# Attention of a hybrid layer stack: heads taken two at a time, output computed with channels on the partitions

### What does this kernel compute?

```python
HQ_B, HKV_B, DH_B = 8, 2, 64          # 8 query heads, 2 key/value heads of 64 channels
SEQ, CTX_LEN, WINDOW, BLK = 256, 256, 128, 128

# latent queries (token tiles 2, 3): 256 context keys and the latent keys within the window
s_loc = where(valid, q @ k_window * DH_B**-0.5, -inf)
s_ctx = q @ k_context * DH_B**-0.5
p = softmax(concat([s_loc, s_ctx, sink_of_head]))      # the sink column takes no value
yb = p_loc @ v_window + p_ctx @ v_context

# context queries (token tiles 0, 1): the 256 context keys and the sink; layer 0 only
yb_c = softmax(concat([q_c @ k_c * DH_B**-0.5, sink]))[..., :256] @ v_c

y = (sigmoid(gate_a) * (ya @ w_oa) + sigmoid(gate_b) * (yb @ w_ob)) @ w_o
```

### What was edited?

- Heads are taken in pairs (h, h+1), in the order 0, 4, 2, 6: 16 pairs in layer 0, 8 in layer 1. The two heads' scores are issued one behind the other, on rows 0 to 63 and 64 to 127 of the array, into two banks; two pairs are held, so scores take banks 0 to 3. The transposes have banks 4 and 5, once; the outputs banks 6 and 7.
- VectorE takes `den = 1 / (sum + sink term)` for each pair as soon as exp is done, and GpSimd multiplies the probabilities by it before they are transposed.
- ScalarE, not VectorE, copies the transposed probabilities from PSUM.
- The values are the stationary operand (64 columns), the transposed probabilities of two heads (256 columns) the moving one; key/value head 0 goes to columns 0 to 63 of the array and head 1 to columns 64 to 127. One such step (`quad`) serves four heads. The output has channels on partitions, so VectorE copies it straight to `ybT`, and the merge has the transposes of `orow` alone. `w_ob` is loaded in the matching order.
- Operands of the attention are placed anew in memory. `gsq` now shares memory with `zero_tile`, so VectorE waits in layer 0 for the store of zeros (`y_zeroed`) before it squares `orow`.

```diff
 # PE
+def quad(m):
+    pe.wait_ge(s["at_tev"], c0["at_tev"] + 2 * m + 2)
+    if m % 2 == 0 and j >= 2:
+        pe.wait_ge(s["at_y"], c0["at_y"] + j - 1)
+    for q in range(nk):
+        for g in range(GB):
+            mm = pe.matmul(bank[6 + j % 2][64 * g:64 * g + 64, 256 * (m % 2):256 * (m % 2) + 256],
+                           arow[:, q, A_V + g * DH:A_V + (g + 1) * DH],
+                           probT[:, m % 2, 2 * g:2 * g + 2, q * P:(q + 1) * P], start=q == 0, stop=q == nk - 1)
+    mm.then_inc(s["at_o"], 1)
...
-for n in range(len(units) + 2):
-    ...
-    pe.matmul(bank[n % 2][:, 0:keys], qT[rows, t, (h // 2) * P:(h // 2 + 1) * P], kt[rows, 0:keys], ...)
-    ...
-        mm = pe.transpose(bank[2 + m % 2][:, q * P:(q + 1) * P], prob[:, m % 2, q * P:(q + 1) * P], ident)
-    ...
-        mm = pe.matmul(bank[4 + j % 2][:, h * DH:(h + 1) * DH], probT[:, m % 2, q * P:(q + 1) * P],
-                       arow[:, q, A_V + (h // 4) * DH:A_V + (h // 4 + 1) * DH], start=q == 0, stop=q == nk - 1)
+for n in range(len(pairs) + 2):
+    if n < len(pairs):
+        if n >= 2:
+            pe.wait_ge(s["at_p"], c0["at_p"] + n - 1)
+        for o in range(2):
+            mm = pe.matmul(bank[2 * (n % 2) + o][:, 0:keys], qT[rows, t, (h // 2) * P:(h // 2 + 1) * P], kt[rows, 0:keys], ...)
+        mm.then_inc(s["at_s"], 1)
+    if 2 <= n < len(pairs) + 2:
+        m = n - 2
+        pe.wait_ge(s["at_n"], c0["at_n"] + m + 1)
+        if m:
+            pe.wait_ge(s["at_tev"], c0["at_tev"] + m)
+        for o in range(2):
+            for q in range(pairs[m][3] // P):
+                mm = pe.transpose(bank[4 + o][:, q * P:(q + 1) * P], prob[:, m % 2, o, q * P:(q + 1) * P], ident)
+        mm.then_inc(s["at_tr"], 1)
+    if n >= 4 and n % 2 == 0:
+        quad(n // 2 - 2)
+quad(len(pairs) // 2 - 1)
 # PE, merge: both waits come first, then the transposes of orow only
+pe.wait_ge(s["o_ya"], c0["o_ya"] + len(act_t))
+pe.wait_ge(s["at_y"], c0["at_y"] + len(act_t))
 # GpSimd
+for n, (j, t, h, keys, _) in enumerate(att_pairs(l)):
+    pool.wait_ge(s["at_den"], c0["at_den"] + n + 1)
+    p = prob[:, n % 2, :, 0:keys]
+    pool.tensor_tensor(p, p, den[:, t, h:h + 2].rearrange("p (h o) -> p h o", o=1).to_broadcast([P, 2, keys]),
+                       ALU.mult).then_inc(s["at_n"], 1)
 # ACT
+for n in range(len(pairs) + 2):
+    if n < len(pairs):
+        act.wait_ge(s["at_nm"], c0["at_nm"] + n + 1)
+        if n >= 2:
+            act.wait_ge(s["at_tr"], c0["at_tr"] + n - 1)
+        for o in range(2):
+            ... # exp of the sink, exp of the scores with their sum
+        last.then_inc(s["at_p"], 1)
+    if n >= 2:
+        m = n - 2
+        act.wait_ge(s["at_tr"], c0["at_tr"] + m + 1)
+        if u >= 2:
+            act.wait_ge(s["at_o"], c0["at_o"] + u - 1)
+        for o in range(2):
+            last = act.copy(probT[:, u % 2, 2 * g + o, 0:keys], bank[4 + o][:, 0:keys])
+        last.then_inc(s["at_tev"], 1)
 # DVE
+for n in range(len(pairs) + 4):
+    if n < len(pairs):
+        ... # mask and maximum of both heads, one scalar_tensor_tensor for the bias
+    if 1 <= n <= len(pairs):
+        dve.wait_ge(s["at_p"], c0["at_p"] + n)
+        link(dve.tensor_tensor(den[:, t, h:h + 2], den[:, t, h:h + 2], esk[:, t, h:h + 2], ALU.add))
+        dve.reciprocal(den[:, t, h:h + 2], den[:, t, h:h + 2]).then_inc(s["at_den"], 1)
...
+    if n >= 7 and n % 4 == 3:
+        dve.wait_ge(s["at_o"], c0["at_o"] + 2 * j + 2)
+        dve.tensor_copy(ybT[:, :, t * P:(t + 1) * P], bank[6 + j % 2][:, :].rearrange(...)).then_inc(s["at_y"], 1)
```

More of the change, by code:

```diff
@@ L211, in build @@
         faded = slot45[:, 1040:2064].rearrange("p (d h j) -> p d h j", d=2, j=P)
+        qT = vrow
+        kTA, kTB = QK[:, 0, :], QK[:, 1, :]
         tk = carve(slot45, 0)
-        qT, kTA, kTB = tk(NT, 4 * P), tk(NT * P), tk(NT * P)
-        prob, probT = tk(2, 512), tk(2, 512)
+        prob, probT = tk(2, 2, 512), tk(2, 4, 512)
         gsq = tk(NT * HA, P)
-        yb = QK[:, 0:4, :]
         yaT, ybT = QK[:, 4:8, :], krow
@@ L260, in build @@
             "sc_vn": 8, "sc_fade": 6, "o_sq": 1, "o_rs": 1, "o_ya": NT,
-            "kt_mm": 1 + NT, "kt_ev": 1 + NT, "at_s": NT * HB, "at_nm": NT * HB, "at_p": NT * HB, "at_tr": NT * HB,
-            "at_tev": NT * HB, "at_o": NT * HB, "at_y": NT, "mT_mm": 2 * NT, "mT_ev": 2 * NT, "mg_mm": 8 * NT,
+            "kt_mm": 1 + NT, "kt_ev": 1 + NT, "at_s": 4 * NT, "at_nm": 4 * NT, "at_p": 4 * NT, "at_den": 4 * NT, "at_n": 4 * NT, "at_tr": 4 * NT,
+            "at_tev": 4 * NT, "at_o": 2 * NT, "at_y": NT, "mT_mm": NT, "mT_ev": NT, "mg_mm": 8 * NT,
             "mg_a": 4 * NT, "mg_d": 4 * NT, "m2_mm": 2 * NT, "m2_ev": 2 * NT, "y_mm": 2 * NT, "y_ev": 2 * NT,
@@ L267, in build @@
         }
-        last = {"row_mm": 8, "kt_mm": 3, "kt_ev": 3, "at_s": 16, "at_p": 16, "at_tr": 16, "at_o": 16, "mT_mm": 4, "mT_ev": 4,
+        last = {"row_mm": 8, "kt_mm": 3, "kt_ev": 3, "at_s": 8, "at_tr": 8, "at_o": 4, "mT_mm": 2, "mT_ev": 2,
                 "mg_mm": 16, "mg_a": 8, "mg_d": 8, "m2_mm": 4, "m2_ev": 4, "y_mm": 4, "y_ev": 4, "h2row": 2, "r_tr": 2, "r_mm": 2,
@@ L314, in chunks @@
             oa = a["w_oa"][l].rearrange("(k p) n -> p k n", p=P)
-            ob = a["w_ob"][l].rearrange("(k p) n -> p k n", p=P)
+            ob = a["w_ob"][l].rearrange("(g j d) n -> g d j n", g=GB, d=DH)
             for c in (1, 0, 2, *ROWS):
@@ L321, in chunks @@
                 yield ("m1", n), [(0, 512, w_in[:, :, C_GB + 512 * n:C_GB + 512 * n + 512])]
-                yield ("m2", n), [("lo", 512, oa[:, :, 512 * n:512 * n + 512]), ("hi", 512, ob[:, :, 512 * n:512 * n + 512])]
+                yield ("m2", n), [("lo", 512, oa[:, :, 512 * n:512 * n + 512]),
+                                 *(("hi", g, ob[g, :, :, 512 * n:512 * n + 512]) for g in range(GB))]
             for n in range(2):
@@ L436, in merge_evac, with att_pairs @@
             return ("mg_a" if step < 2 else "mg_d"), half * 2 * nact + (step % 2) * nact + j + 1
-        def att_units(l):
+        def att_pairs(l):
             return [(j, t, h, 4 * P if t >= 2 else 2 * P, (5 - t) if t >= 2 else None)
-                    for j, t in enumerate(active(l)) for h in range(HB)]
+                    for j, t in enumerate(active(l)) for h in (0, 4, 2, 6)]
         def mod_bank(l, g):
@@ L475, in load_chunk @@
                     if k0 != "mod":
-                        dst = dst[:, 4:8, :] if k0 == "hi" else dst[:, 0:4, :] if k0 == "lo" else dst[:, :, 0:width]
+                        dst = dst[DH * width:DH * width + DH, 4:8, :] if k0 == "hi" else dst[:, 0:4, :] if k0 == "lo" else dst[:, :, 0:width]
                     sp.dma_start(dst, src).then_inc(ring_loaded[slot[n]], 16)
@@ L556, in layer @@
                 if l == 0:
-                    sp.wait_ge(s["mT_mm"], c0["mT_mm"] + 2 * len(active(l)))
+                    sp.wait_ge(s["mT_mm"], c0["mT_mm"] + len(active(l)))
                     load_mod_rows(1)
@@ L1061, in attention @@
             def attention(l, s, c0):
+                def quad(m):
+                    j, t, _, keys, _ = att_pairs(l)[2 * m]
+                    nk = keys // P
+                    pe.wait_ge(s["at_tev"], c0["at_tev"] + 2 * m + 2)
[7 more added lines that the diff above has]
+                    mm.then_inc(s["at_o"], 1)
                 pe.wait_ge(s["sc_st"], c0["sc_st"] + 8)
@@ L1074, in attention @@
                 pe.wait_ge(s["kt_ev"], c0["kt_ev"] + 1 + len(active(l)))
-                units = att_units(l)
-                for n in range(len(units) + 2):
-                    if n < len(units):
-                        j, t, h, keys, _ = units[n]
+                pairs = att_pairs(l)
+                for n in range(len(pairs) + 2):
+                    if n < len(pairs):
+                        j, t, h, keys, _ = pairs[n]
                         if n >= 2:
                             pe.wait_ge(s["at_p"], c0["at_p"] + n - 1)
[L1082 to L1092, removed]
-                            mm = pe.transpose(bank[2 + m % 2][:, q * P:(q + 1) * P], prob[:, m % 2, q * P:(q + 1) * P], ident)
-                        mm.then_inc(s["at_tr"], 1)
[L1095 to L1102, removed]
-                            mm = pe.matmul(bank[4 + j % 2][:, h * DH:(h + 1) * DH], probT[:, m % 2, q * P:(q + 1) * P],
-                                           arow[:, q, A_V + (h // 4) * DH:A_V + (h // 4 + 1) * DH], start=q == 0, stop=q == nk - 1)
-                        mm.then_inc(s["at_o"], 1)
@@ new lines, in attention @@
+                        for o in range(2):
+                            kt = kTA if h // (HB // GB) == o else kTB
+                            rows = slice(64 * o, 64 * o + 64)
+                            mm = pe.matmul(bank[2 * (n % 2) + o][:, 0:keys], qT[rows, t, (h // 2) * P:(h // 2 + 1) * P], kt[rows, 0:keys],
+                                           start=True, stop=True)
+                        mm.then_inc(s["at_s"], 1)
```

(69 more changed lines are left out.)

### Where does the old version spend its time?

One profiled execution on the slowest core, in us unless ns is written; L12 is line 12 of the kernel. 1 busy time (PEld: TensorE's weight loads), 2 busy tenths in 40 slices (PEclk: granted clock), 3 DMA queues, 4 the chain that ended last, 5 costly groups with the idle time before them and its releaser, 6 DMA issues.

```text
span 2018.9 us, 24108 instructions
## 1 busy us (share of the span) xinstructions
PE 1681.8 (83%) x9981; PEld 975.7 (48%) x9981; DVE 747.4 (37%) x1408; ACT 317.1 (16%) x628; POOL 133.2 (7%) x146
## 2 busy tenths in 40 slices
PE   3999979899999985999999819896889993977762
PEld 1436469566444443555554405554866442544441
DVE  2335757744544244001000045377663435100002
ACT  2253111321000010000000013621021001100001
POOL 1012201000000001000000010220100000000000
PEclk8999989657999995999999958998965996988996
DMA  9731243200221786999999251122120427899994
GB/s 338 270 126 44 73 124 107 84 1 1 104 73 33 284 339 232 337 368 372 374 368 382 73 200 42 65 93 87 40 84 0 153 77 281 315 382 380 382 391 160
DMA packets 179139, 385.56 MB, mean 191 GB/s; under 512 B 37742, under 2 KB 41990, under 8 KB 172886
## 3 DMA queue, kind: packets, MB, share of 16 engines
q1 hardware_dynamic: 162182, 343.91, 47.2%
q0 software_dynamic: 8080, 27.50, 4.3%
q10 hardware_dynamic: 8768, 12.59, 1.7%
HBM read 356.64 MB, written 27.33 MB: 190 GB/s over the span
## 4 chain that ended last, share of the span: by engine, by line
PE 66%; SPq 13%; DVE 9%; DMA 6%; ACT 3%; issue 2%; ACTq 0%; POOL 0%; DVEq 0%; POOLq 0%
PE bank L1133 12%; SPq L580 10%; PE bank L1234 7%; PE bank L866 6%; PE bank L953 6%; PE bank L1156 4%; PE bank L1085 4%; PE bank L1262 4%; PE bank L805 3%; PE bank L1103 3%; PE bank L1238 3%; PE bank L1093 2%; PE bank L1267 2%; PE bank L890 2%; SPq L520 1%
## 5 line engine op out<-in xcount | busy, mean ns | idle before, releaser
L1234 PE MATMUL bank<-RING,WORK 128*64 128x256 f32 x2048 | 249.6, 400 | 53.4 <-DMA RING<-in_w_gate 34.8
L1234 PEld LDWEIGHTS bank<-RING,WORK 128*64 128x64 f32 x2048 | 160.8, 144 | 142.9 <-issue 86.3
L1133 PE MATMUL bank<-RING,HT 128*128 128x512 f32 x384 | 165.7, 593 | 1.6 <-DVE WORK L2080 1.6
L866 PE MATMUL bank<-HT,RING 128*128 128x512 f32 (+1 forms) x384 | 162.6, 579 | 4.9 <-DVE HT L1702 3.3
L1262 PE MATMUL bank<-RING,WORK 128*64 128x512 f32 x512 | 127.5, 608 | 17.3 <-ACT WORK L1562 16.1
L2264 DVE TENSOR_TENSOR WORK<-bank,WORK 128x384 f32<-128x384 f32 (+1 forms) x32 | 15.7, 491 | 339.9 <-PE bank L1234 172.3
L1133 PEld LDWEIGHTS bank<-RING,HT 128*128 128x128 f32 x384 | 72.8, 190 | 93.1 <-issue 90.9
L866 PEld LDWEIGHTS bank<-HT,RING 128*128 128x128 f32 x384 | 74.4, 198 | 87.5 <-issue 82.0
L805 PE MATMUL bank<-RING,HT 128*128 128x496 f32 (+3 forms) x320 | 112.9, 509 | 3.3 <-DMA RING<-in_w_in 3.3
L2255 DVE COPY WORK<-bank 128x512 f32<-128x512 f32 x32 | 22.1, 692 | 185.2 <-PE bank L1267 115.0
L805 PEld LDWEIGHTS bank<-RING,HT 128*128 128x128 f32 x320 | 60.6, 191 | 53.1 <-issue 45.1
(11 more groups left out here) (336 smaller groups left out, 1972.6 us busy)
## 6 DMA issues: line engine op xcount, KB each, us to landing
RING<-in_w_gate SPq DMA_DIRECT2D x34, 2048.0 KB, 10.6
RING<-in_w_up SPq DMA_DIRECT2D x34, 2048.0 KB, 13.2
RING<-in_w_down SPq DMA_DIRECT2D x34, 2048.0 KB, 16.2
RING<-in_w_mod SPq DMA_DIRECT2D x24, 2048.0 KB, 8.6
RING<-in_w_in SPq DMA_DIRECT2D x18, 2048.0 KB, 8.6
RING<-in_w_o SPq DMA_DIRECT2D x4, 2048.0 KB, 7.9
expert_rows<-WORK ACTq DMA_DIRECT2D x64, 128.0 KB, 6.3
expert_rows<-RING POOLq DMA_DIRECT2D x1, 5120.0 KB, 19.2
```

Of the source, the lines that this page charges most:

```text
L866: mm = pe.matmul(bank[i % 2][:, n], w[:, k, (c % 4) * P:(c % 4 + 1) * P], HT[:, k, n], start=k == 0, stop=k == KD - 1)
L1133: mm = pe.matmul(bank[n % 8][:, :], lhs[:, k, t * P:(t + 1) * P], w[:, k0 + k, :], start=k == 0, stop=k == nk - 1)
L1234: mm = pe.matmul(bk[64 * q:64 * q + 64, 0:256], xT[:, u, k * C:k * C + 64], w[:, k, 256 * q:256 * q + 256], start=k == 0, stop=k == KD - 1)
```

### How fast was the old version?

| | value |
|---|---|
| time, median of 3 runs | 2028.46 us (2022.08 to 2036.68) |
| the profiled execution, its own time | 2020.83 us |
| span of its profile | 2018.9 us |
| mean granted clock of TensorE | 0.88 |
| PE busy | 1681.8 us, 83% |
| DVE busy | 747.4 us, 37% |
| ACT busy | 317.1 us, 16% |
| POOL busy | 133.2 us, 7% |

### What was expected?

TensorE was taken to bound the attention at clock 0.50. Savings of 50 us (512-key pairs), about 1 for each of 8 256-key pairs and 4 (merge), less about 6 a layer, were summed to -46; expected 1980 us, range 1950 to 2012.

### Faster or slower?

The edit saved 3.4% of the run time.

| | before | after |
|---|---|---|
| median of 4 runs each, same chip | 2025.27 us (2017.95 to 2036.68) | 1954.63 us (1950.68 to 1956.67) |
| ratio, 95% interval | | 0.9657 (0.9626 to 0.9687) |
| span of the profiled execution | 2018.9 us | 1953.7 us |
| mean granted clock over the span | 0.88 | 0.909 |
| layer 0, first scores to first matmul of the merge | 364.4 to 489.8: 125.4 us | 363.1 to 449.4: 86.2 us |

The two attention stages are shorter by 39.2 and 26.8 us, 66.0 together, and the span by 65.2: the whole gain lies in them, and what stands behind moved up with them. In this document "stage" means the stretch from the first scores to the first matmul of the merge, read from the timeline of each trace.

What follows compares the result with a forecast made beforehand.

Steps and rivals of the forecast that it cites:

- TensorE bounds the attention before, 9.3 us a pair: 512-key attention, kernel before: TensorE busy all 20 of 20 us at clock 0.50; 4.65 us a unit, 9.3 a pair.
- The two row groups run side by side: Attention scores: the two heads' matmuls overlap on the array's row groups, so a pair's scores need 2.0 us at clock 0.50.
- the case without overlap: Attention scores: if row groups do not overlap, TensorE needs 7.1 us a pair plus waits; 15 to 20 us won, near 2010.
- Output 0.9 us a pair at the old clock: Attention output step: with column halves overlapping, a pair's output takes about 0.9 us at clock 0.50, against 1.8 a unit before.
- Transposes, copy, exp and transposes again set the pace, 6.1 us: 512-key attention after: two exp 2.1, two copies 1.3, transposes 2.2, handovers 0.5, about 6.1 us a pair.
- GpSimd's product takes 2.1 to 3.1 us and just fits: Attention after: GpSimd's product over 1024 columns takes 2.1 to 3.1 us beside the chain of waits and should just fit.
- The feared slow case: Attention: scores serial, GpSimd above 3 us and its product in the loop; a pair over 10 us, with drains 2045 us.
- 256-key pairs save about 1 us each: 256-key attention: the 8 pairs save about 1 us each, since ScalarE's fixed costs do not halve.
- Half the merge's transposes go, 4 us: Merge behind the attention: half of its transposes go, saving some 4 us in both layers.
- A longer drain and the late transposes of the other branch, 6 us a layer: Attention: a longer drain through GpSimd and the other branch's transposes waiting for the attention cost about 6 us a layer.
- The sum is -46 us: Whole kernel: savings in 512-key pairs, 256-key pairs and the merge, less drain and waiting, come to -46 us.
- The clock is the open term: Attention: longer unbroken matmul runs may lift the clock to 1.0; a pair then takes 5 us, 20 us more gained, near 1960.

Runs made afterwards that it cites:

- order of pairs alone: Kernel before, two heads' scores issued together into four banks, with an identity transpose on all rows between them so nothing is packed; 2016.73 us, ratio 0.9952.
- superfluous matmul: Kernel before with only scores packed, plus a useless matmul (64 rows, 256 columns) beside the scores in each 512-key pair; 1977.88 us, ratio 0.9753.

### Why the time fell by more than was forecast

The kernel went from 2025.27 to 1954.63 us, by 70.6, where 48 had been forecast (1980) and 46 was the sum. The main cause is that TensorE, which alone set the pace of the attention at a granted clock of 0.50, has much less array time for a pair of heads; the part of this that counts most is the two heads' scores side by side on the two row halves. Put alone into the kernel before, this one edit gave 1967.66 us, a ratio of 0.9711 against 0.9657 for the whole change. The second cause is the granted clock, which rose from 0.50 to 0.78 on average in the 512-key stretch of layer 0. The two stand in for each other: with neither scores nor output side by side, but all else of the change in place, 45 of the 70 us remained, at a clock of 0.86 in that stretch. What a pair of heads with 512 keys takes, in us:

| kernel | clock 0.5 | clock 1.0 |
|---|---|---|
| before | 9.3 | not seen |
| order of pairs alone, nothing packed | 9.51 | 5.08 |
| scores packed alone | 7.10 | 4.91 |
| the whole change | 6.4 (estimate) | 4.65 |

After the change the waits form a ring that closes every two pairs: transposes, output, the next scores, VectorE's mask and maximum, ScalarE's exp and copies, transposes again. The estimate is half of that ring with TensorE's steps as they last at 0.5: 1.9 + 3.6 + 2.0, and 5.3 for the other engines' steps and handovers. Read down the columns, the change is worth 2.9 us a pair at clock 0.5, 46 us for 16 pairs; at 1.0 it is worth 0.4 against the order of pairs alone, some 7 us. Read across, the clock is worth more than 4 us where nothing is packed and under 2 after the change. The two gains are not a sum: each leaves the other less. Measured in layer 0, with the clock at both levels, are 5.3 us a pair, 4.0 below before, 64 us for the 16.

Point by point:

- *TensorE bounds the attention before, 9.3 us a pair.* It holds. The order of pairs without packing repeats it at 9.51 with its one extra matmul.
- *The two row groups run side by side.* They do: at clock 0.5 four score instructions take 2.08 us, two take 2.07. With a matmul between the two heads' scores the kernel took 1978.64 us, a ratio of 0.9759 to the kernel before against 0.9657, so some 20 us more than the change in full. The prediction had put the case without overlap near 2010, some 30 us too high; it left the clock at 0.50 there too. The Trainium skill says the same of row groups ("TensorE: Matmul & The Clock Gate", Part 3: Packing small matmuls — row/col tiling): matmuls in different row groups run at the same time; the trace agrees.
- *Output 0.9 us a pair at the old clock.* Mis-sized by two. Sixteen instructions of 256 columns serve four heads and take 3.6 us at 0.5, so 1.8 a pair; 0.9 is about its price at 1.0, where the sixteen take 1.95. How the 0.9 was worked out the prediction does not say; the row that it names beside it, 249.6 us for 2048 instructions of the experts or 0.12 each, would give 1.0 for the eight of a pair, and those ran at a clock of 1.00 between 900 and 1100 us. However it was reached, a price of the high clock stood in a sum for the low one. The stationary values and the column halves still halve the 3.6 us a pair of before.
- *Transposes, copy, exp and transposes again set the pace, 6.1 us.* The kind of limit was right, the ring was not. It goes over two pairs, takes 9.3 us in all at clock 1.0, and also holds the output, the scores behind it in TensorE's order, and VectorE's mask and maximum of two heads (2.1 us), none of which the sum had. At clock 0.5 the true ring comes out at 6.4, close to 6.1, because one omission and the overlap of two pairs cancelled; this was luck.
- *GpSimd's product takes 2.1 to 3.1 us and just fits.* It takes 1.89 us for 1024 columns (the median) and fits with room: TensorE's transposes waited for it 2.3 us in all in layer 0, all of it at the first pair, whose product of 512 columns took 3.01 us, and 23.0 for ScalarE's copies. The feared slow case (product above 3 us and in the ring, 2045 us) did not come.
- *256-key pairs save about 1 us each.* They save 1.4: 4.02 us between the transposes of neighbouring pairs (385.72, 389.74, 393.76) against 5.42 for two heads before. The reason given, ScalarE's fixed costs, was not it: VectorE sets the pace there, as the last section shows. With the scores packed alone these pairs saved nothing (384.21 to 389.62 is 5.41); the chain of waits there holds 2.3 us of TensorE, and VectorE most of the rest.
- *Half the merge's transposes go, 4 us.* From the first of them to the merge's first matmul 7.0 us before and 3.5 after in layer 0, 4.8 and 2.0 in layer 1: 6.3 in both.
- *A longer drain and the late transposes of the other branch, 6 us a layer.* Too small, and most of it stands at the start, which had no term. The first transposes now wait for two heads' scores, exp and GpSimd's product: from the first scores to them pass 6.8 us in layer 0 and 8.8 in layer 1, against 2.2 and 3.5 before. The first scores and first transposes of layer 1, kernel before (first), then after:

```profile
1478.71 1.13 PE L1085 MATMUL bank<-RING 64*128 64x512 f32 x4 [1.90 <-DVE RING L2034]
1482.20 1.11 PE L1093 MATMUL bank<-CON,RING 128*128 128x128 f32 x4 [2.35 <-ACT RING L1460]
```

```profile
1441.60 1.99 PE L1105 MATMUL bank<-WORK 64*128 64x512 f32 x8 [1.90 <-DVE WORK L2065]
...
1450.44 1.97 PE L1115 MATMUL bank<-CON,RING 128*128 128x128 f32 x8 [1.82 <-POOL RING L677]
```

  The pairs and the merge's transposes save about 83 us (8 pairs at 4.0, 8 at 4.2, 8 at 1.4, and 6.3), the two stretches of attention 66.0, so start and drain cost about 17, an estimate, where 12 had been put.
- *The sum is -46 us.* Its terms as listed, 50, 8 and 4 less 12, make 50; the written sum is 4 short. *The stages behind move up with it:* they did, the span fell by 65.2 us and the two stretches by 66.0.
- *The clock is the open term; at 1.0 a pair takes 5 us and the time is near 1960.* This is the step that made the forecast too small: the sum kept the clock at 0.50, and it rose. The branch with the clock up was 20 us better and came within 6 us of the result. At 1.0 a pair took 4.65 us; on average it took 5.3, for the clock was up only part of the time. Its reason, "longer unbroken runs of matmuls", is not shown.

That the clock matters by itself is shown by three runs. With neither scores nor output packed, but everything else of the change in place, TensorE has about as much work for a pair as before, and still the kernel took 1983.51 us, 45 below the one before, at a clock of 0.86 between 403 and 440 us. With the order of pairs alone seven of ten executions spread over 27 us, and the two shortest had the higher clock (0.893 against 0.879 to 0.885). With packed scores and one superfluous matmul a pair took 4.91 us in one layer and 7.96 in the other, by the same code. What releases the clock stays open. Where it rose, in layer 0, transposes and outputs were running: at about 422 us with the scores packed alone, 2.2 us behind the last score; at about 442.7 with the order of pairs alone, 3.4 us behind it; with the superfluous matmul before 408.7, at most 2.4 us behind it, a wait of 1.0 included. After the whole change it was down at 424 after a wait of 3.1 us, which had stood before the fast turn at 414.8 as well; with the order of pairs alone it fell at 1487 where TensorE had waited 0.8 us at a time. The Trainium skill says that the point at which the clock changes shifts between runs of one kernel ("TensorE: Matmul & The Clock Gate", Part 1: The HAM clock gate); the mean clocks of the executions with the order of pairs alone are in line with it.

What the rest of the change (values as weights, GpSimd's scaling, ScalarE's copies) brings beyond packed scores is the difference of 0.9711 to 0.9657, intervals that overlap. By the two stretches from the first scores to the merge's first matmul it is 11.6 us in the profiled executions, 3.5 of them the merge's transposes in layer 0. These parts were not run apart.

### What carries over to other kernels?

Where matmuls with 64 rows alternate with others and TensorE is busy throughout, issue two of them back to back on the two row halves: with four banks instead of two this was one small edit, and it brought most of what a rewrite of the stage brought. Price every TensorE term at both levels of the granted clock before summing, and count a float32 matmul as two instructions; a change that cuts array time or alters the order can come with another clock, and packing and clock pay for the same microseconds. Give a deeper pipeline a term for its start. Once packed, follow the chain of waits through a whole turn in each engine's program order: here the output stood in front of the next scores, and it, not the copy alone, was in the ring.

### What did the runs show of the hardware?

- The same instructions, in the same order, ran nearly all pairs with 512 keys of one layer at a granted clock of 0.5 and those of the other at 1.0 (7.96 and 4.91 us a pair). In the kernel before, TensorE was busy all 20 of 20 us between 440 and 460 us, and its granted clock there was 0.50.
- Column halves issued one behind the other cost 2.86 us for sixteen instructions and 1.95 side by side, at clock 1.0: a gain of a third, not of a half. Rows: 2.4 against 1.1 us, the small matmul between them included.
- GpSimd's product slows VectorE where both read SBUF. In the 256-key stretch of the kernel after:

```profile
374.89 1.04 POOL L677 TENSOR_TENSOR RING<-RING,small 128x512 f32<-128x512 f32 x1 [1.25 <-DVE small L2083]
374.92 1.05 DVE L1683 TENSOR_TENSOR small<-small 128x16 f32<-128x16 f32 x1
...
378.88 1.41 POOL L677 TENSOR_TENSOR RING<-RING,small 128x512 f32<-128x512 f32 x1 [2.95 <-DVE small L2083]
...
379.43 1.41 DVE L2056 TENSOR_TENSOR WORK<-WORK,small 128x512 f32<-128x512 f32 x1
```

An operation on 16 columns, 0.17 us in the kernel before, lasts as long as GpSimd's; the product of 128x512 by a broadcast row lasts 1.41 us for 0.69 in the kernel before, and GpSimd's own 1.41 for 1.04. VectorE's maxima of 512 columns, which read PSUM, kept their 0.69 us (397.98, beside a product that began at 397.83). The Trainium skill names this as a lock: a VectorE instruction with two SBUF inputs and a GpSimd instruction that reads SBUF shut each other out for their length ("SBUF — State Buffer", Who interferes with whom); the 16-column row agrees. With 256 keys the slowed operation (L2056) stands in the chain of waits, at 384.51, 388.53 and 392.55, once in each of three pairs:

```profile
384.51 1.42 DVE WORK L2056
```

That is 0.7 us a pair more than the 0.69 it took before, about 2 us in all, an estimate. With 512 keys VectorE's maxima were in the ring and lost nothing.
